# Gated-DeltaNet scan on one core: gate sums and the first decay in the projection, part of the sample tile in the last prompt tile

**Profiler page.** How to read it: one execution, slowest core, us unless ns; L and a number is a source line. 1 busy time by engine, 2 the same in 40 slices (tenths; PEclk the granted TensorE clock), 3 DMA queues, 4 the chain that set the end, 5 groups by cost and what they waited for, 6 DMA issues and landing times. The chain is left out here.

```text
span 1640.7 us, 29956 instructions
## 1 busy us (share of the span) xinstructions
PE 1523.1 (93%) x12190; PEld 1024.1 (62%) x12190; DVE 578.2 (35%) x1388; ACT 415.3 (25%) x985; POOL 220.0 (13%) x334
## 2 busy tenths in 40 slices
PE   6799999799999988999977999987899999999996
PEld 4455667666776645666656888875566666665442
DVE  3211100267776541336633555535610110000333
ACT  3100011257666511221333444431200000000101
POOL 0100000145544320000001212114000000000000
PEclk9899999879999999999986999985899999999998
DMA  9402201311140231110020000000241111100111
GB/s 397 164 1 91 90 26 40 108 46 46 46 178 1 86 119 56 31 46 26 26 31 8 9 16 3 3 2 17 86 180 39 39 39 39 39 0 0 52 77 58
DMA packets 60202, 96.85 MB, mean 59 GB/s; under 512 B 18058, under 2 KB 48298, under 8 KB 55914
## 3 DMA queue, kind: packets, MB, share of 16 engines
q1 hardware_dynamic: 55770, 85.43, 15.3%
q10 hardware_dynamic: 3504, 6.42, 1.1%
q0 software_dynamic: 800, 3.15, 0.5%
HBM read 86.59 MB, written 12.55 MB: 60 GB/s over the span
## 5 line engine op out<-in xcount | busy, mean ns | idle before, releaser
L188 PE MATMUL ogP<-hT,ow 128*128 128x352 f32 x720 | 216.6, 459 | 0.0
L188 PE MATMUL gfP<-hT,gw 128*128 128x352 f32 x672 | 205.5, 463 | 5.7 <-DMA gw<-in_w_feat 5.7
L188 PEld LDWEIGHTS ogP<-hT,ow 128*128 128x128 f32 x720 | 136.4, 190 | 74.2
L188 PEld LDWEIGHTS gfP<-hT,gw 128*128 128x128 f32 x672 | 126.9, 192 | 72.4 <-DMA gw<-in_w_feat 6.2
L1000 POOL TENSOR_SCALAR ss<-ss,inv,gates 128x640 f32<-128x640 f32 (+7 forms) x128 | 99.5, 782 | 388.6 <-DVE inv L960 388.6
L188 PE MATMUL featP<-hT,w 128*128 128x352 f32 x384 | 115.4, 460 | 0.0
L286 PE MATMUL tokP<-cmp_place,hT 128*128 128x404 f32 x256 | 89.6, 512 | 8.8 <-PEq L2236 8.8
L2066 ACT ACTIVATE sg<-ogP 128x1056 f32<-128x1056 f32 x16 | 16.8, 1050 | 318.9 <-PE ogP L188 318.9
L188 PEld LDWEIGHTS featP<-hT,w 128*128 128x128 f32 x384 | 72.4, 190 | 38.7
L913 ACT ACTIVATE ss<-ss,low 128x640 f32<-128x640 f32 (+7 forms) x128 | 92.6, 725 | 7.9 <-DVE low L948 5.6
L870 PE MATMUL tP<-ident,ss 128*128 128x128 f32 (+6 forms) x592 | 85.6, 289 | 2.1 <-DVE ppT L813 2.1
(11 more groups left out here) (400 smaller groups left out, 2091.6 us busy)
## 6 DMA issues: line engine op xcount, KB each, us to landing
xc<-in_w_ada SPq DMA_DIRECT2D x4, 2048.0 KB, 17.1
ow<-in_w_gm SPq DMA_DIRECT2D x7, 1024.0 KB, 4.9
xc<-in_cmp_pool SPq DMA_DIRECT2D x48, 128.0 KB, 2.1
gw<-in_w_feat SPq DMA_DIRECT2D x6, 1024.0 KB, 4.9
hT<-in_xT SPq DMA_DIRECT2D x8, 528.0 KB, 6.8
w<-in_w_feat SPq DMA_DIRECT2D x4, 1024.0 KB, 5.0
qkv<-in_w_out SPq DMA_DIRECT2D x2, 2048.0 KB, 11.2
qkv<-in_x SPq DMA_DIRECT2D x8, 512.0 KB, 3.5
```

The source lines that it names most:

```text
L188: mm = pe.matmul(out[:, b, 0:TB], w[:, k, ft * P:(ft + 1) * P], x[:, k, b * TB:(b + 1) * TB], start=(k == 0), stop=(k == KT - 1))
```

**Old kernel.**

- median of 3 runs: 1642.0 us
- profiled execution, its own time: 1642.32 us
- its span: 1640.7 us
- TensorE busy: 1523.1 us, 93%
- VectorE / ScalarE / GpSimd busy: 578.2 / 415.3 / 220.0 us
- feature projection, its matmuls: 636.1 to 849.3 us
- scan block: about 852.5 to 1155.8 us
- granted clock, 863 to 882 us: 0.50
- granted clock, 908 to 1068 us: 1.00
- granted clock, 1092 to 1130 us: 0.57, then 0.50

**Reference program.**

```python
g = -exp(a_log) * softplus(a + dt_bias); beta = sigmoid(b)
gc = cumsum(g)                                   # within a chunk
decay = exp(where(tri, gc[:, None] - gc[None], -inf))
lmat = where(strict, (k * beta) @ k.T * decay, 0)
tmat = inverse(eye + lmat)                       # unit lower triangular
u, w = tmat @ (v * beta), tmat @ (k * beta * exp(gc))
a_intra = where(tri, q @ k.T * decay, 0)
# chunk by chunk, with state s:
v_new = u - w @ s
o = (q * exp(gc)) @ s + a_intra @ v_new
s = s * exp(gc[-1]) + (k * exp(gc[-1] - gc)).T @ v_new
```

**Modification.**

1. The tables `tri`, `tot`, `seq`, `msk` are loaded in the projection stage. TensorE makes the gate sums before projection group 3 and the first tile's row products before groups 4 and 5; VectorE and ScalarE do their parts between the convolutions (two visits of Exp among the Silu passes). The buffers are shared between the two stages.
2. The scan starts with the turns of tile 0. GpSimd's two large clears come behind the first key scalings.
3. The sample tile's decay rows, three of its five turns, its Gram products, and the products with decay stand in levels 1 to 5 of the last prompt tile, in small buffers of their own. The other two turns and the first step of its inverse stand inside the last tile's `finish_inverse` and `join2`.
4. Behind that, the order of the tail is new: the products with the loaded states come before the last prompt tile's `state` and `outputs`.
5. The block no longer waits for the stores of the sample states; the output stage waits for them before it loads `w_out` over their buffer.

```diff
@@ stage_gdn_project @@
+                def gate_sums():
+                    pe.wait_ge(ld, 16 * 4)
+                    pe.wait_ge(step, 5)
+                    pe.matmul(sumP[:, 0:64], tri[:, 0:P], ab_t[:, 0:QT, 0:H])
...
+                    for h in range(H):
+                        mm = pe.matmul(perP[:, 8 * h:8 * h + 8], ab_t[0:NS, QT, h:h + 1].to_broadcast([NS, P]), seq[:, :])
+                    mm.then_inc(g_prod, 1)
+                def decay_rows(a):
+                    if a:
+                        pe.wait_ge(exp_ready, 1)
+                    for q in range(4):
+                        mm = pe.matmul(rowP(a)[:, q * P:(q + 1) * P], ab_t[:, 0, 4 * a + q:4 * a + q + 1].to_broadcast([P, P]), tri[:, 0:P])
+                    mm.then_inc(row_prod, 1)
                 for g in range(NZ + NF):
+                    if g == 3:
+                        gate_sums()
+                    if g in (4, 5):
+                        decay_rows(g - 4)
@@ scalar @@
+                    if f == 3:
+                        act.wait_ge(g_read, 3)
+                        act.activation(gex[:, 0:QT], gst[:, 0:QT], ACT.Exp)
...
+                    if f == 6:
+                        act.wait_ge(dec_in, 2)
+                        for h in range(H):
+                            x = act.activation(dec[:, h, :], dec[:, h, :], ACT.Exp, bias=ngc[:, 0, h:h + 1])
+                        x.then_inc(dec_ready, 2)
@@ vector @@
                 for f in range(NF):
                     convolve(f)
+                    if f == 2:
+                        gate_parts()
+                    if f == 3:
+                        beta_decays()
+                        first_decay(0)
+                    if f == 4:
+                        first_decay(1)
@@ stage_gdn_scan, sync @@
-                        sp.dma_start(T["out"]["gdn_s"][half[h2], j], SS[...]).then_inc(st_out, 16)
-                sp.wait_ge(st_out, 16 * (2 + 2 * NJ))
+                        sp.dma_start(T["out"]["gdn_s"][half[h2], j], SS[...]).then_inc(T["samples_out"], 16)
+                sp.wait_ge(st_out, 32)
@@ gpsimd @@
                 decayed(QT, NS)
-                late(QT, NS)
+                po.wait_ge(ld, 32)
+                po.wait_ge(m1_done, QT)
                 for c in range(2):
-                    po.wait_ge(smp_act, 11 + c)
-                    po.tensor_tensor(keM[c], ke[:, c, :, 0:NS]...
+                    po.wait_ge(smp_act, 12 + c)
+                    po.tensor_tensor(keM[c], keS[:, c]...
+                late(QT, NS)
@@ tensor @@
-                for a in range(2):
-                    rows(0, a)
                 for n in range(3):
                     turn(0, n)
...
+                            if more: rows(t + 1, 0)      # level 1
+                            else: sample_rows()
+                            if more: turn(t + 1, 0)      # level 3
+                            else: sample_turns()
+                            if more: kk(t + 1, 0)        # level 5
+                            else: sample_kk()
...
                 finish_inverse(QT - 1)
+                pe.wait_ge(smp_dve, 4)
+                for h in range(H):
+                    mm = pe.transpose(XZ[0:NS, 1, h * NS:(h + 1) * NS], xtS[:, h, :], ident[0:NS, 0:NS])
...
                 join2(QT - 1)
                 keys_state(QT - 1)
-                (decay rows) queries_state (five turns) new_values (Gram) outputs state
-                (turn of xtS) (ltS @ xS) (yS @ xtS) (keM @ SS)
+                (ltS @ xS) queries_state (yS @ xtS) new_values (keM @ SS) state outputs
@@ vector, last tile only @@
+                        if not more and li == 1:
+                            dve.wait_ge(smp_pe, 1)
+                            sample(dve.tensor_tensor(dS, head32(G[0:NS, 0, 0:H * NS]), spread_to(msk[0:NS, P:P + NS], NS, H), ALU.add), wait=False)
+                        if not more and li == 5:
+                            sample_gram()
@@ stage_output, sync @@
+                        sp.wait_ge(T["samples_out"], 16 * 2 * NJ)
```

More of the change, by code:

```diff
@@ L1044, in stage_gdn_project @@
         rows = lambda t: P if t < QT else NS
+        tri, tot, seq, msk, gst, gex, ngc, bex, dec, eglS = (T["scan_" + n] for n in ("tri", "tot", "seq", "msk", "gst", "gex", "ngc", "bex", "dec", "eglS"))
+        ld, g_prod, g_read, exp_ready, row_prod, dec_in, dec_ready = (
+            T["scan_" + n] for n in ("ld", "g_prod", "g_read", "exp_ready", "row_prod", "dec_in", "dec_ready"))
+        sumP, perP, rowP = qP[:, 0, 0:144], qP[:, 0, 144:208], lambda a: qP[:, 1 - a, :]
         samples = lambda r: r[:, SEQ + 3:CW].rearrange("p (b t) -> p b t", b=NB)
@@ L1059, in _ @@
                     if n == 1:
-                        sp.dma_start(st[:], T["in"]["conv_state"]).then_inc(ld_c, 16)
+                        sp.dma_start(st, T["in"]["conv_state"]).then_inc(ld_c, 16)
                         sp.dma_start(cwt[:], T["in"]["conv_w"]).then_inc(ld_c, 16)
                         sp.dma_start(ab[:], T["in"]["gdn_ab"]).then_inc(ld_g, 16)
+                    if n == 2:
+                        for name in ("tri", "tot", "seq", "msk"):
+                            sp.dma_start(T["scan_" + name][:], T["in"][name]).then_inc(ld, 16)
                 sp.wait_ge(tail_ready, NF)
@@ L1072, in turn @@
                     pe.wait_ge(u_ready, 4 * (c + 1))
+                    if c == 0:
+                        pe.wait_ge(dec_in, 2)
                     for t in tiles:
@@ L1151, in _ @@
                         silu(f - 1)
+                    if f == 3:
+                        act.wait_ge(g_read, 3)
+                        act.activation(gex[:, 0:QT], gst[:, 0:QT], ACT.Exp)
+                        act.activation(gex[0:NS, QT], gst[0:NS, QT], ACT.Exp)
+                        for h2 in range(2):
+                            x = act.activation(eglS[HD * h2:HD * h2 + HD], perP[HD * h2:HD * h2 + HD].rearrange("p (j a b) -> p j a b", a=2, b=NB)[:, :, h2, :], ACT.Exp)
+                        x.then_inc(exp_ready, 1)
+                    if f == 6:
[3 more added lines that the diff above has]
+                        x.then_inc(dec_ready, 2)
                     if f == 1:
@@ L1230, in normalise, with gate_parts, beta_decays, first_decay @@
                         dve.tensor_tensor(x, x, ss[0:m, t, H * c:H * (c + 1)].unsqueeze(2).to_broadcast([m, H, HD]), ALU.mult)
+                def gate_parts():
+                    dve.wait_ge(g_prod, 1)
+                    g_of = lambda c: gst[:, 0:QT, c, :]
+                    dve.tensor_copy(g_of(0), sumP[:, 0:64].rearrange("p (t h) -> p t h", h=H))
+                    dve.tensor_copy(g_of(1), sumP[:, 64:128].rearrange("p (t h) -> p t h", h=H))
+                    dve.tensor_copy(gst[0:NS, QT, 0:2, :], sumP[0:NS, 128:144].rearrange("p (c h) -> p c h", h=H)).then_inc(g_read, 1)
+                    dve.wait_ge(g_read, 1)
+                    dve.tensor_tensor(g_of(2), g_of(1), g_of(0), ALU.subtract).then_inc(g_read, 1)
+                    dve.tensor_tensor(gst[0:NS, QT, 2, :], gst[0:NS, QT, 1, :], gst[0:NS, QT, 0, :], ALU.subtract).then_inc(g_read, 1)
+                    dve.tensor_scalar(ngc[:, 0:QT], g_of(0), -1.0, None, ALU.mult)
+                    dve.tensor_scalar(ngc[0:NS, QT], gst[0:NS, QT, 0, :], -1.0, None, ALU.mult).then_inc(g_read, 1)
+                def beta_decays():
+                    dve.wait_ge(exp_ready, 1)
+                    dve.tensor_tensor(bex[:, 0:QT], gex[:, 0:QT, 0, :], ab_t[:, 0:QT, H:2 * H], ALU.mult)
+                    dve.tensor_tensor(bex[0:NS, QT], gex[0:NS, QT, 0, :], ab_t[0:NS, QT, H:2 * H], ALU.mult).then_inc(g_read, 1)
+                def first_decay(a):
+                    dve.wait_ge(row_prod, a + 1)
+                    if a == 0:
+                        dve.wait_ge(ld, 16 * 4)
+                    dve.tensor_tensor(dec[:, 4 * a:4 * a + 4, :], rowP(a).rearrange("p (h t) -> p h t", h=4), msk[:, 0:P].unsqueeze(1).to_broadcast([P, 4, P]), ALU.add).then_inc(dec_in, 1)
                 for f in range(NF):
                     convolve(f)
+                    if f == 2:
[5 more added lines that the diff above has]
+                        first_decay(1)
                     if f == 9:
@@ L1251, in stage_gdn_scan @@
         NL = 6
-        tri = sb("tri", [P, P + NS])
-        tot = sb("tot", [NS, P])
-        seq = sb("seq", [NS, NB])
         seqm = sb("seqm", [P, NB, NS])
-        msk = sb("msk", [P, P + NS])
         lvl = sb("lvl", [P, NL + 2, HD])
[L1258 to L1262, removed]
+        tri, seq, msk, gex, ngc, bex, dec, eglS = (T["scan_" + n] for n in ("tri", "seq", "msk", "gex", "ngc", "bex", "dec", "eglS"))
+        g_read, exp_ready, row_prod, dec_in, dec_ready = (T["scan_" + n] for n in ("g_read", "exp_ready", "row_prod", "dec_in", "dec_ready"))
         kb = [sb(f"kb{n}", [P, 512]) for n in range(4)]
@@ L1310, in stage_gdn_scan @@
```

(175 more changed lines are left out.)

35 lines of the change are left out of this document (12 added, 23 removed).

**Estimate beforehand.** The prediction took the scan's start to be bound by a serial chain, not by an engine. Start 13, scan's end 14, block's end 3, less 3 for the last tile's levels, gave 27 us gained: 1615 us, range 1603 to 1627.

**Effect.** New time over old: 0.9772, so faster.

The changed kernel took 1604.93 us (median of 4 runs, 1600.99 to 1605.78) beside 1641.71 us before: ratio 0.9772, 95% interval 0.9758 to 0.9787, a gain of 37 us where 27 were forecast. The two profiled executions took 1642.32 and 1605.05 us.

| stretch | before, us | after, us | difference |
|---|---|---|---|
| span's start to projection's last copy | 852.27 | 858.11 | +5.8 |
| from there to the first level's matmuls | 30.3 | 11.7 | -18.6 |
| first level to the last tile's first join | 209.5 | 212.1 | +2.7 |
| first join to the sample tile's first spread | 42.6 | 17.6 | -25.1 |
| first spread to the output stage | 21.2 | 19.9 | -1.3 |

What follows compares the result with a forecast made beforehand.

Steps and rivals of the forecast that it cites:

- The tail: Scan's end: 12 us of TensorE idle time and about 5 us of work go, save 3 us new waits: 14 us gained.
- The start: Scan's start: first level 18 us earlier, less about 5 us of matmuls moved into the projection: 13 us net gain.
- ScalarE's visits to Exp: Projection: extra Exp passes fall on a ScalarE that is a quarter busy and should delay nothing.
- The levels of the last tiles: Last tile's levels: placed work (eight small Exp passes, copies, 2 us of matmuls) stands between the steps: about 3 us lost.
- The end of the block: Last VectorE pass to next stage: without the wait for the stores, 3 of 3.7 us go.

**Why the prediction was right in direction and 10 us short.**

The kernel took 1604.93 us beside 1641.71 us; 1615 us was forecast, with a range of 1603 to 1627. The main cause of the gain: the tail of the scan, from the last prompt tile's first join to the sample tile's first spread, shrank from 42.6 to 17.6 us, and the start brought 12.7 us more. With the changed start and the old tail the kernel took 1627.06 us beside 1638.15 us, and its tail was still 42.0 us long.

The tail by what TensorE did in it, from the traces:

| kernel | tail, us | busy | idle | mean granted clock |
|---|---|---|---|---|
| before | 42.6 | 29.5 | 13.1 | 0.56 |
| changed | 17.6 | 15.6 | 2.0 | 1.00 |
| changed, products in the old order | 27.3 | 24.4 | 2.9 | 0.62 |
| changed, TensorE's wait before `join2` longer by 1.5 us | 25.0 | 21.7 | 3.3 | 0.73 |

- **The tail** is the step that failed in size: "12 us idle and about 5 us of its work, save some 3 us of new waits: about 14 us gained". It gained 25.1. Idle time fell by 11.1 us, and the matmuls that were placed elsewhere had taken 3.3 us there (rows and Gram products 1.0 each; three of five turns about 1.35 of 2.25, an estimate by their number). That makes 14.4 us, close to the 14 of the forecast, but partly by luck: the waits gave 2 us more than the 9 forecast, the moved work nearly 2 less than 5. The other 10.7 us, TensorE's busy time less those 3.3, are a term that the sum did not have: the matmuls that stayed ran at full clock. The forecast took the old clock for granted; the windows of before showed 0.57 and 0.50 there. The three changed kernels of the table run the same matmuls in the tail, and where the clock was at half for some 20 and 14 us of it, TensorE was busy for 8.8 and 6.1 us longer.
- **Why the clock stayed up** is shown in part. The kernel before, with its wait before `join2` filled with transposes that nothing reads, kept full clock until its next wait; its tail was 5.5 us shorter and the kernel 4 to 5 us faster. The changed kernel with that wait lengthened lost the clock in its profile, and its four executions took 1609 to 1612 us. Yet of nine executions of the changed kernel itself, at 1601 to 1606 us but for one at 1611.42, one of the two profiled lost the clock for 3 us, and with the products in the old order it fell at the same place, ahead of any reordered code. So removing the long waits let the clock stay up, but did not secure it.
- **The new order** of the products was forecast with no term of its own. With the old one TensorE was idle for 0.9 us more in the tail; the time, 1609.00 us (1604.80 to 1613.12), mixes this with the clock. So about 1 us is seen of it, and its own price is not settled.
- **The start** was forecast as 18 us gained less 5 us of matmuls moved into the projection, 13 net. Measured: 18.6 less 5.8, 12.7 net. Reading a serial chain by cutting the moved links out of the timeline worked, and so did the rule that work moved into a full engine is paid at that engine's clock there. ScalarE's visits to Exp held TensorE up nowhere: it was busy throughout the projection, which grew by little more than TensorE's own added work.
- **The levels of the last tiles** were forecast to lose 3 us and lost 2.7. Only half of that is the placed work: the last tile's levels went from 24.7 to 26.1 us. The rest lies in the first tile, whose levels ran at half clock for 9.1 us after their start instead of 7.1. So this term came out nearly right by luck.
- **The end of the block** was forecast to give 3 of 3.7 us. VectorE's last pass to the next stage went from 3.7 to 1.9 us, and the whole stretch from the first spread on gave only 1.3 us: leaving a block costs more than the 0.7 us left to it.

Part of the idle time that went hung on two engines in each other's way: before, VectorE's first step of the sample's inverse took 4.93 us for a 32x256 product, recorded as starting just ahead of two GpSimd products of 4.59 us together, and TensorE waited 6.5 us for what followed it. The same step took 0.41 us at its new place, and the one behind it 1.15 us beside a GpSimd product. The Trainium skill, "SBUF — State Buffer", section "SBUF: two separate sides", says that a VectorE operation with two inputs in SBUF and a GpSimd operation that reads SBUF lock one shared pair of ports for a whole instruction. The trace agrees: VectorE's product ended 0.28 us after the second GpSimd product. The rows of the kernel before:

```profile
1117.39 4.93 DVE L1901 TENSOR_TENSOR xt<-at,lvl 32x256 f32<-32x256 f32 x1
1117.45 4.59 POOL L1375 TENSOR_TENSOR lt<-ke,seqm 128x1024 f32<-128x1024 f32 x2
```

**What to carry to other kernels.**

When a change removes waits of TensorE in a stretch with a low granted clock, don't price what stays at that clock: look which wait stands ahead of the fall, and give a second sum at full clock if the change fills it. Work that must be done anyway is best placed in such a wait. Here the sample tile's turns left gaps of only 0.5 and 0.6 us of a 2 us wait, and in the profile in which the clock held, the matmuls that stayed took 10.7 us less; in two other profiles with the same turns the clock fell there all the same. To split such a gain, compare TensorE's busy and idle time over the same matmuls. For a serial start, cut the moved links out of the timeline and charge them at the clock of the place they move to.

**What was not expected of the hardware.**

- In a wait of 2.0 us, after a stretch in which TensorE was busy about 85% of the time, the clock fell to half, and it stayed there through 11 us of matmuls without a break (1096 to 1107 us, kernel before). Filling the wait with 1.7 us of matmuls with no purpose made the kernel 4 to 5 us faster.
- The same program kept full clock in one profile and lost it for 3 us in another, with gaps of only 0.5 and 0.6 us, and the kernel with the products in the old order lost it for 20 us at the same place. The Trainium skill, "TensorE: Matmul & The Clock Gate", section "What's actually happening", says that the window in which activity is watched runs free and does not restart with the kernel, so the point where the clock turns differs between runs. These three profiles agree that it differs. A single profile of such a stretch can mislead by some microseconds.
- Full clock came back before the tail's end wherever it had been lost for long, each time during the products with the loaded states, groups of 64 short matmuls: at about 1132 us in the kernel before, 1121 us with its wait filled, 1117 us with the start alone changed, 1096 us with the wait put back, 1103 us in the old order. In the kernel before it had not come back in the 11 us of other matmuls without a break.
